# The step loop of five engines: 33 written-out steps against a loop of two steps with 14 passes

## The chip, the core and the metric

The kernel runs on one core of a Trainium2 chip. The core has a matrix engine (PE; its weight loads are listed as PEld), a vector engine (DVE), a scalar engine (ACT), GpSimd (POOL) and a sync engine (SP) that here issues all data transfers. Each of the five has its own instruction stream, and they meet only at semaphores. The metric is the time of one execution in microseconds (us), the median over repeated runs.

## The reference

One layer over 4096 frames of width 1024. The input is normalised, projected by one matrix, and the columns go to two groups of heads that end in one output projection:

```python
h = rmsnorm(x, pre_norm_w[l])
proj = jnp.einsum('bsd,de->bse', h, w_in[l])
(qa, ka, va, za, ba, aa, qb, kb, vb, zb) = jnp.split(proj, IN_OFFSETS, axis=-1)
qkv = jax.nn.silu(causal_depthwise_conv(jnp.concatenate([qa, ka, va], axis=-1), conv_w[l]))
o_a = gated_deltanet(q, k, v, aa, ba, ...)        # 4 heads x 128, state carried over chunks of 64
o_a = rmsnorm(o_a, dn_out_norm_w[l]) * jax.nn.silu(za)
o_b = sliding_window_sink_attention(rope(qb), rope(kb), vb, sw_sinks[l])   # 8 query, 2 kv heads x 64
o_b = o_b * jax.nn.silu(zb)
y = jnp.einsum('bse,ed->bsd', jnp.concatenate([o_a, o_b], axis=-1), w_out[l])
x = x + rmsnorm(y, post_norm_w[l])
```

The delta rule of group A is a recurrence over chunks. Inside a chunk it needs the inverse of a unit lower triangular matrix.

## The kernel before

The 4096 frames are cut into 32 tiles of 128 (`NT` is 32). The kernel works in steps t = 0 to 32. Step t projects tile t (`proj`), mixes tile m = t - 1 (`mix`: delta rule, attention, output projection) and normalises and turns tile t + 1 (`prep`). So step 0 has no mixing, step 32 has nothing but mixing, and steps 1 to 31 are alike except that step 31 prepares nothing and step 1 has special cases for m = 0.

Every engine has a block of its own with a function `step(t, p, mix, proj, prep)` that emits the instructions of that engine for one step; p is t % 2 and chooses between two banks and two buffers. `run_steps(eng, step)` calls it for all t. There is no scheduler: the order of each engine's stream is the order in which the code is written.

On PE the projection matmuls are cut into 26 pieces, and `fill(n)` (L373 for pieces of 24 matmuls of 128 columns, L380 for wider ones) puts n of them between the pieces of the mixing, so that PE has work while others prepare the next operand. The inverse is built in six levels (`level_p`, `level_t`, L395, L406 and L412), each a round trip PE, DVE (`couple` L901, `update` L907), ACT (`copy_u` L655), PE. A step ends on PE with the second half of the output projection (L558, 24 matmuls of 512 columns) and starts with L435, L439, L445, L449, a fill of 72 matmuls, and L388.

On DVE the step holds among others the short convolution (`convolve`, L817 and L819, four operations for each of four taps and three groups) with the small operations of the decay gate put between them (`gates`, L853 to L887), and at its start `finish` (L1106), which scales the output of the tile before. On ACT `conv_tanh` (L623) stands ahead of `copy_u` of level 4. POOL rotates the queries (`rotate` L1198 and L1200, and L1233) and adds the residual (L1259). SP issues four transfers a step (L318, L321, L327, L329).

A wait is `done(eng, event, tile)`: the engine waits until the semaphore of the event has reached tile + 1, or tile * per + at + 1 for an event with several counts in a step (`Nth`). One of an instruction's waits rides on the instruction; any more go to a semaphore instruction of the engine's sequencer ahead of it, which the trace lists under L72 as EVENT_SEMAPHORE. The code accepts an expression in place of a number for t: all tests of `first` and of negative tiles ask `isinstance(m, int)`, and `bass.ds` takes an address that is computed.

In the kernel before, t is a Python number in every step, so all 33 steps stand in each stream one behind the other.

Of the kernel before, what the change touches and what calls it, by code (L numbers as in the profile page):

```python
# [74 lines left out]
def build(nc, x, pre_norm_w, w_in, conv_w, dn_a_log, dn_dt_bias, dn_out_norm_w, sw_sinks, w_out,  # L75
# [3 lines left out]
    NT = SEQ // TOK  # L79
# [4 lines left out]
    with ExitStack() as ctx:  # L84
# [193 lines left out]

        def run_steps(eng, step):

            for t in range(NT + 1):
                step(t, t % 2, t > 0, t < NT, t < NT - 1)


        @block.sync
        def _(sp):
# [27 lines left out]
            def step(t, p, mix, proj, prep):  # L314
# [7 lines left out]
                if mix:  # L322
# [6 lines left out]
                    sp.dma_start(out[0, bass.ds(m * TOK, TOK), :], y_out[:, :]).then_inc(stored, 16)  # L329

            run_steps(sp, step)
            sp.wait_ge(stored, NT * 16)


        @block.tensor
        def _(pe):
# [243 lines left out]
            turn_x(0)  # L580
            pe.wait_ge(w_lo_ready, 2 * NC)
            run_steps(pe, step)


        @block.scalar
        def _(act):
# [167 lines left out]
            for c in range(NC):  # L754
                act.wait_ge(w_loaded[c], 64)
                for part in range(2):
                    r = slice(COLS // 2 * part, COLS // 2 * part + COLS // 2)
                    if c and part == 0:
                        act.wait_ge(w_lo_ready, 2 * c - 1)
                    f(w_half[:, c, 0, r], w_raw[:, c + 1, r], ACT.Identity, scale=row_scale[:, c:c + 1]).then_inc(  # L760
                        w_hi_ready, 1)
            run_steps(act, step)


# [557 lines left out]
```

## Time and profile before

| what | value |
|---|---|
| median of 3 runs | 2502.64 us (2501.93 to 2506.53) |
| profiled execution, its own time | 2501.93 us |
| its span, first to last instruction | 2500.1 us |
| PE busy | 94% of the span |
| DVE busy | 66% |
| ACT and POOL busy | 30% and 23% |
| mean granted clock of PE | 0.993 of full speed |
| instruction fetch, queues q8 and q14 | 216 packets with 3.54 MB, and 64 with 0.52 MB |

The busy share of an engine is an average over the whole span. The set-up, in which PE waits for the weights, takes about the first 92 us; 33 steps follow. The queue q8 carries 16 KB packets and q14 8 KB packets: they bring the instructions themselves to the engines. An instruction takes 64 bytes.

### The profile page before, as it was taken

Reading aid. Unit: us, or ns where it says so; the run is one execution under the profiler, and the core shown is the slowest. Engines: PE = TensorE matmul, PEld = TensorE weight load, DVE = VectorE, ACT = ScalarE, POOL = GpSimd, SP = SyncE. Lnnn points to the kernel's source line nnn. Section 1 sums busy time; section 2 is a strip of 40 time slices with the busy share of each in tenths; the row PEclk is TensorE's granted clock in tenths of the full one; section 3 lists DMA queues with packets and bytes.
Section 4 is the critical chain, followed back from the end, with each engine's and each line's share of the span. In section 5 each row is a group of like instructions: output and inputs, shape, how many; then the busy total and the mean of one; then the engine's idle time right before and its main releaser. Section 6 shows DMA issues by size and latency. Waiting matters only on the chain.

```text
span 2500.1 us, 63526 instructions
## 1 busy us (share of the span) xinstructions
PE 2350.8 (94%) x27393; PEld 2041.1 (82%) x27393; DVE 1639.6 (66%) x4489; ACT 744.5 (30%) x1816; POOL 574.0 (23%) x746
## 2 busy tenths in 40 slices
PE   0589999999999999999999999999999999999996
PEld 0488888888888888888888888888888888888875
DVE  5876666666666666666666666666666666666663
ACT  1533332322332232333233233223233323223321
POOL 0112222222222222222222222222222222222221
PEclk9999999999999999999999999999999999999997
DMA  7000000000000000000000000000000000000000
GB/s 302 19 20 28 28 22 7 28 28 28 28 28 2 28 28 28 28 28 23 6 28 28 28 28 28 2 28 28 28 28 28 22 8 28 28 28 28 20 2 26
DMA packets 26330, 75.35 MB, mean 30 GB/s; under 512 B 5129, under 2 KB 9538, under 8 KB 25026
## 3 DMA queue, kind: packets, MB, share of 16 engines
q1 hardware_dynamic: 26050, 71.29, 8.3%
q8 instruction: 216, 3.54, 0.6%
q14 instruction: 64, 0.52, 0.1%
HBM read 54.50 MB, written 16.78 MB: 29 GB/s over the span
## 4 chain that ended last, share of the span: by engine, by line
PE 87%; DVE 9%; ACT 2%; issue 1%; DMA 1%; SPq 0%; POOLq 0%; POOL 0%; DVEq 0%; ACTq 0%
PE bank L373 30%; PE bank L558 13%; PE bank L395 11%; PE bank L380 10%; PE bank L388 8%; DVE qkv L819 4%; PE bank L412 3%; PE bank L526 2%; PE bank L492 2%; DVE w_raw L1156 1%; PE bank L513 1%; PE bank L351 1%; PE bank L435 1%; ACT inv_u L655 1%; PE bank L406 1%
## 5 line engine op out<-in xcount | busy, mean ns | idle before, releaser
L373 PE MATMUL bank<-xt_half,w_raw 128*128 128x128 f16 x15360 | 933.5, 220 | 54.4 <-DVE w_raw L1156 53.9
L373 PEld LDWEIGHTS bank<-xt_half,w_raw 128*128 128x128 f16 x15360 | 897.3, 98 | 60.8 <-DVE w_raw L1156 54.1
L819 DVE SCALAR_TENSOR_TENSOR qkv<-conv_in,cols,qkv 128x128 f32<-128x128 f32 x1152 | 409.3, 397 | 3.5
L380 PE MATMUL bank<-w_raw,xt_half 128*128 128x264 f16 (+1 forms) x1536 | 282.9, 328 | 0.0
L655 ACT ACTIVATE inv_u<-bank 128x512 f32<-128x512 f32 x160 | 95.0, 594 | 458.1 <-PE bank L412 458.1
L380 PEld LDWEIGHTS bank<-w_raw,xt_half 128*128 128x128 f16 x1536 | 148.8, 101 | 76.7 <-issue 5.3
L395 PEld LDWEIGHTS bank<-prod,inv_u 128*128 128x128 f32 x1280 | 161.5, 193 | 47.5 <-DVE prod L901 36.8
L395 PE MATMUL bank<-prod,inv_u 128*128 128x64 f32 x1280 | 165.8, 273 | 32.8 <-ACT inv_u L655 32.0
L907 DVE TENSOR_TENSOR inv_t<-inv_t,bank 128x256 f32<-128x256 f32 x160 | 67.4, 421 | 191.0 <-PE bank L395 191.0
L1216 POOL TENSOR_TENSOR shared<-shared,small 128x1024 f32<-128x1024 f32 x32 | 60.7, 1898 | 569.2 <-DVE small L1009 569.2
L395 PEld LDWEIGHTS bank<-inv_t,mt 128*128 128x128 f32 x1280 | 161.0, 192 | 17.2 <-issue 5.7
L558 PE MATMUL bank<-w_o,inv_t 128*128 128x512 f16 x768 | 172.7, 382 | 2.1 <-DVE inv_t L1092 2.1
L623 ACT ACTIVATE tanh_c<-qkv 128x512 f32<-128x512 f32 x96 | 60.5, 630 | 377.1 <-DVE qkv L819 377.1
L558 PE MATMUL bank<-w_o,out_b_half 128*128 128x512 f16 x768 | 171.0, 379 | 0.0
L395 PE MATMUL bank<-inv_t,mt 128*128 128x64 f32 x1280 | 166.5, 273 | 1.7 <-DVE inv_t L907 1.7
L901 DVE TENSOR_TENSOR prod<-bank,masks 128x256 f32<-128x256 f32 x160 | 67.0, 419 | 140.7 <-PE bank L395 140.7
L558 PEld LDWEIGHTS bank<-w_o,inv_t 128*128 128x128 f16 x768 | 74.2, 98 | 86.7 <-DVE inv_t L1092 2.4
L558 PEld LDWEIGHTS bank<-w_o,out_b_half 128*128 128x128 f16 x768 | 73.9, 98 | 83.0
L834 DVE SCALAR_TENSOR_TENSOR w_raw<-tanh_z,bank 128x512 f32<-128x512 f32 x64 | 43.7, 683 | 121.2 <-ACT tanh_z L632 121.2
L1249 POOL TENSOR_TENSOR small<-small 128x1 f32<-128x1 f32 x32 | 6.2, 193 | 430.5 <-ACT prod L747 430.5
L1198 POOL TENSOR_TENSOR q_rot<-shared,rot_tab 128x512 f32<-128x512 f32 x32 | 40.6, 1268 | 262.5 <-ACT shared L711 262.5
L412 PE MATMUL bank<-c,inv_t 128*128 128x128 f32 x640 | 100.1, 280 | 0.0
(204 smaller groups left out, 3638.8 us busy)
## 6 DMA issues: line engine op xcount, KB each, us to landing
x_in<-in_x_dram SPq DMA_DIRECT2D x32, 512.0 KB, 4.4
y_out<-in_x_dram SPq DMA_DIRECT2D x32, 512.0 KB, 4.2
out_dram<-y_out SPq DMA_DIRECT2D x32, 512.0 KB, 3.0
w_raw<-in_w_in_dram SPq DMA_DIRECT2D x8, 1024.0 KB, 13.3
w_o<-in_w_out_dram SPq DMA_DIRECT2D x8, 512.0 KB, 13.5
w_raw<-in_w_in_dram SPq DMA_DIRECT2D x8, 384.0 KB, 12.1
w_raw<-in_w_in_dram SPq DMA_DIRECT2D x8, 256.0 KB, 13.3
rot_tab<-in_rotary_dram SPq DMA_DIRECT2D x32, 64.0 KB, 4.1
```

The lines of the kernel that those rows point to most:

```text
L373: last = mm(dst[:, 128 * b:128 * b + 128], w_half[:, c, ws, col:col + 128], xt_half[:, xs, c, :], start=(c == 0 and ws + xs == 0), stop=(c ...
L380: last = mm(dst[:, 0:n_col], xt_half[:, xs, c, :], w_half[:, c, ws, col:col + n_col], start=(c == 0 and ws + xs == 0), stop=(c == NC - 1 a ...
L388: last = mm(bank[b][:, 128 * h:128 * h + 128], lhs[:, h, :], right[:, h, :] if len(right.shape) == 3 else right, start=start, stop=stop)
L395: last = mm(bank[b][0:parts, at + 64 * h:at + 64 * h + 64], lhs[:, h, 0:parts], right[:, h, :, :], start=True, stop=True)
L412: last = nc.tensor.transpose(heads(3)[:, h, :], inv_t[:, h, :], ident)
L558: last = mm(bank[4 + n][:, :], src[:, xs, i, :], w_out_half(c)[:, ws, 512 * n:512 * n + 512], start=(begin and i == 0 and xs + ws == 0), s ...
L623: f(tanh_c[:, :], qkv[:, 4 * g:4 * g + 4, :].rearrange("p h n -> p (h n)"), ACT.Tanh, scale=0.5).then_inc(tanh_c_ready[g], 1)
L655: f(inv_u[:, :, :], heads(3), ACT.Copy).then_inc(u_ready[lv].sem, 1)
L819: last = v.scalar_tensor_tensor(dst, conv_in[:, b, i:i + TOK], tap, dst, ALU.mult, ALU.add)
L901: v.tensor_tensor(halves(prod[:, :, :], lv, 0), packed(2, 0, lv), mask_halves(masks[:, lv, :], lv, 0), ALU.mult).then_inc(p_ready[lv].sem, 1)
L907: v.tensor_tensor(dst, dst, packed(2, 256, lv), ALU.subtract).then_inc(t_ready[lv].sem, 1)
L1216: g.tensor_tensor(soft[:, :, :], soft[:, :, :], bc(row_sum, 128), ALU.mult).then_inc(soft_ready, 1)
```

## The change

`run_steps` no longer writes out every step. Steps 0 and 1 stand in front, then comes a hardware loop whose body holds two steps (t = 2i + 2 and t = 2i + 3, for i = 0 to 13), and steps 30, 31 and 32 stand behind it. Each of the five engines gets a loop of its own, with its own counter; the engines meet at semaphores alone, as before, and nothing else joins them at the end of a pass. In the body, t is an expression in the counter. The tile to wait for, and the address of a transfer, are then computed by instructions of the engine's sequencer (REGISTER_ALU, and ISA for several fused into one), and each pass ends with a compare-and-branch. Line numbers behind `run_steps` grow by 6.

```diff
         def run_steps(eng, step):
 
-            for t in range(NT + 1):
-                step(t, t % 2, t > 0, t < NT, t < NT - 1)
+            step(0, 0, False, True, True)
+            step(1, 1, True, True, True)
+            with eng.Fori(0, NT // 2 - 2) as i:
+                step(i * 2 + 2, 0, True, True, True)
+                step(i * 2 + 3, 1, True, True, True)
+            step(NT - 2, 0, True, True, True)
+            step(NT - 1, 1, True, True, False)
+            step(NT, 0, True, False, False)
```

PE, the end of a step and the start of the next, as it stands before (w_o and c are the output weights and the constants, names in brackets are the semaphores waited for):

```order
L351 MATMUL bank<-masks,shared 128x128 [waits xl_ready]
L351 MATMUL bank<-masks,shared 128x128 x7
L558 MATMUL bank<-w_o,inv_t 128x512 [waits out_a_ready]
L558 MATMUL bank<-w_o,inv_t 128x512 x23
L435 MATMUL bank<-c,small 128x128 [waits state_ready,g_ready]
L435 MATMUL bank<-c,small 128x128 x3
L439 MATMUL bank<-small,c 128x4 [waits out_a_ready]
L445 MATMUL bank<-c,qkv 128x128 [waits w_ready,o_ready,xt_ready,qkv_ready1]
```

PE after the change, the end of the loop's body (L283 is the loop):

```order
L357 MATMUL bank<-masks,shared 128x128 [waits xl_ready]
L357 MATMUL bank<-masks,shared 128x128 x7
L564 MATMUL bank<-w_o,inv_t 128x512 [waits out_a_ready]
L564 MATMUL bank<-w_o,inv_t 128x512 x23
L283 REGISTER_ALU
L283 COMPARE_AND_BRANCH
```

And its head, to which that branch goes:

```order
L283 ISA
L72 REGISTER_ALU [waits g_ready]
L441 MATMUL bank<-c,small 128x128 [waits state_ready]
L441 MATMUL bank<-c,small 128x128 x3
L445 MATMUL bank<-small,c 128x4 [waits out_a_ready]
L72 REGISTER_ALU [waits qkv_ready1]
L451 MATMUL bank<-c,qkv 128x128 [waits o_ready,w_ready,xt_ready]
```

The matmuls and their order are the same; between two passes stand one addition, the branch, one fused register instruction and two more that compute the tile to wait for and take over a wait.

DVE between the updates of level 4 and level 5, before (qkv is the convolution's output, small the gate's values, inv_t the inverse):

```order
L907 TENSOR_TENSOR inv_t<-inv_t,bank 128x16x16 [waits tp_turn]
L819 SCALAR_TENSOR_TENSOR qkv<-conv_in,cols,qkv 128x128 [waits conv_link]
L858 TENSOR_SCALAR small<-small 128x4 [waits soft_exp_ready]
L859 TENSOR_SCALAR small<-small 128x4
L819 SCALAR_TENSOR_TENSOR qkv<-conv_in,cols,qkv 128x128
L862 RECIPROCAL small<-small 128x4 [waits gate_link]
L819 SCALAR_TENSOR_TENSOR qkv<-conv_in,cols,qkv 128x128
L865 TENSOR_TENSOR small<-small 128x4 [waits gate_link]
L819 SCALAR_TENSOR_TENSOR qkv<-conv_in,cols,qkv 128x128
L868 TENSOR_TENSOR small<-small 128x4 [waits gate_link]
L901 TENSOR_TENSOR prod<-bank,masks 128x8x32 [waits p_turn]
```

The same stretch after the change:

```order
L818 REGISTER_ALU
L825 SCALAR_TENSOR_TENSOR qkv<-conv_in,cols,qkv 128x128 [waits conv_link]
L864 TENSOR_SCALAR small<-small 128x4 [waits soft_exp_ready]
L865 TENSOR_SCALAR small<-small 128x4
L825 SCALAR_TENSOR_TENSOR qkv<-conv_in,cols,qkv 128x128
L855 REGISTER_ALU
L868 RECIPROCAL small<-small 128x4 [waits gate_link]
L825 SCALAR_TENSOR_TENSOR qkv<-conv_in,cols,qkv 128x128
L855 REGISTER_ALU
L871 TENSOR_TENSOR small<-small 128x4 [waits gate_link]
L825 SCALAR_TENSOR_TENSOR qkv<-conv_in,cols,qkv 128x128
L855 REGISTER_ALU
```

Five register instructions have come in (the fifth, L70, stands ahead of the level 5 `couple`), and no operation of the engine has moved.

## Rows read from the trace of the kernel before

**Rows 1.** The page: span, busy time and share, instruction-fetch queues (packets, MB, share).
```profile
span 2500.1 us, 63526 instructions
PE 2350.8 (94%) x27393; PEld 2041.1 (82%) x27393; DVE 1639.6 (66%) x4489; ACT 744.5 (30%) x1816; POOL 574.0 (23%) x746
...
q8 instruction: 216, 3.54, 0.6%
q14 instruction: 64, 0.52, 0.1%
```

**Rows 2.** Windows: stretch, length, busy us of each engine, granted clock (PEclk), DMA.
```profile
core 0: us, PE busy (x) PEld busy (x) DVE busy (x) ACT busy (x) POOL busy (x), PEclk, DMA share, GB/s
...
800.00:1400.00 600.00, 592.14 (x6928) 513.52 (x6926) 396.29 (x1130) 180.42 (x458) 144.63 (x187) 1.00 0.07 24
```

**Rows 3.** Waits of PE and PEld, 150 to 2430 us: total us, times, longest.
```profile
PE bank L395 <- ACT inv_u L655: 30.4, 31, 1.0
...
PEld bank L395 <- DVE prod L901: 34.9, 31, 1.1
```

**Rows 4.** Line L435, first matmul of a step: counts, durations, first and last start.
```profile
L435 PE MATMUL bank<-c,small x256: 272/275/328, 132.1 to 2430.5; 128*128 128x128 f32 x128
```

**Rows 5.** Timeline before that stall of PE: start, us, engine, operation [idle before].
```profile
1216.56 0.34 DVE L819 SCALAR_TENSOR_TENSOR qkv<-conv_in,cols,qkv 128x128 f32<-128x128 f32 x1
1216.62 1.40 POOL L1233 TENSOR_TENSOR q_rot<-q_rot,shared 128x512 f32<-128x512 f32 x1
...
1216.91 1.27 DVE L819 SCALAR_TENSOR_TENSOR qkv<-conv_in,cols,qkv 128x128 f32<-128x128 f32 x1
...
1218.54 0.63 ACT L623 ACTIVATE tanh_c<-qkv 128x512 f32<-128x512 f32 x1 [4.76 <-DVE qkv L819]
1219.08 0.58 ACT L655 ACTIVATE inv_u<-bank 128x512 f32<-128x512 f32 x1
...
1219.80 1.08 PE L395 MATMUL bank<-prod,inv_u 128*128 128x64 f32 x8 [0.98 <-ACT inv_u L655]
```

**Rows 6.** Timeline of PE over the border between two steps.
```profile
1246.13 2.75 PE L558 MATMUL bank<-w_o,inv_t 128*128 128x512 f16 x12
1248.72 1.05 PE L435 MATMUL bank<-c,small 128*128 128x128 f32 x8
...
1254.68 2.00 PE L388 MATMUL bank<-qkv 128*128 128x128 f32 x16
```

**Rows 7.** Line L72 (waits of sequencers): 1244.5 to 1245.2, then 1258.5 to 1259 us.
```profile
L72 PEldq EVENT_SEMAPHORE  x1: 51/51/51, 1244.9 to 1244.9; - x1
...
L72 PEldq EVENT_SEMAPHORE  x2: 51/51/51, 1258.6 to 1258.9; - x2
```

**Rows 8.** Timeline of PE behind the later of those waits.
```profile
1259.63 0.61 PE L466 MATMUL bank<-c,q_rot 128*128 128x128 f32 x4
```

**Rows 9.** Transfers L329 and L318, us from issue to landing.
```profile
DMA to landing us min/median/max: 2.6/3.0/4.5
...
DMA to landing us min/median/max: 3.7/4.4/5.9
```

**Rows 10.** Timeline of DVE over the same border of steps.
```profile
1250.03 0.69 DVE L828 SCALAR_TENSOR_TENSOR qkv<-tanh_c,qkv 128x512 f32<-128x512 f32 x1 [0.70 <-ACT tanh_c L623]
1250.64 0.15 DVE L914 COPY small<-bank 128x4 f32<-128x4 f32 x1
...
1252.35 1.41 DVE L1106 SCALAR_TENSOR_TENSOR shared<-bank,small,w_raw 128x512 f32<-128x512 f32 x2 [0.26 <-POOL small L1253]
```

**Rows 11.** Idle stretches of PE in step 1, and windows with the granted clock there.
```profile
137.80 1.08 PE L445 MATMUL bank<-c,qkv 128*128 128x128 f32 x4 [4.50 <-DVE xt_half L786]
...
148.40 0.66 PE L459 MATMUL bank<-c,qkv 128*128 128x128 f32 x4 [1.43 <-DVE small L916]
...
135.60:142.50 6.90, 4.70 (x36) 4.67 (x37) 6.25 (x20) 0.73 (x3) 0.00 (x0) 0.51 0.01 2
142.50:150.00 7.50, 6.07 (x87) 5.87 (x85) 5.71 (x12) 3.60 (x7) 0.00 (x0) 1.00 0.12 20
```

## The prediction, as it was made before the changed kernel ran

> **What bounds the kernel now.** I read the page's busy times first. PE is busy 94% of the span, DVE 66% [rows 1]. The windows tell whether that holds inside the steps: from 800 to 1400 us PE is busy 592.14 of 600 us at full clock, DVE 396.29 [rows 2]. PE is the bound. The waits of PE say what the missing 8 us are: in 31 steps it stands still once, 0.98 us or so each time, 30.4 us in all, until ACT's `copy_u` is done [rows 3]. The first matmul of a step starts at 132.1 in step 1 and, as the last of a group of eight, at 2430.5 in step 32 [rows 4], so a step takes (2430.5 - 132.1) / 31 = 74.1 us and a pass of the new loop, two steps, about 148 us. Only what makes PE wait, or its own stream longer, can change the time by much.
>
> That one stall has a cause that matters below. PE at 1219.80 waits for ACT's `copy_u` at 1219.08, which stands behind ACT's tanh at 1218.54, which waits for the convolution on DVE. There, one tap takes 1.27 us where its neighbour takes 0.34; the long one lies beside POOL's rotation of 1216.62, 1.40 us long, and ends just after it [rows 5].
>
> **The change part by part.** No engine operation is added, removed or moved. Of 33 steps, 28 run in the loop. What is new is sequencer work of two kinds.
>
> *The branch back.* There are 14 passes, so 13 jumps back on every engine. PE's loop body is long. The page has 27393 matmuls and as many weight loads for 33 steps [rows 1], some 1700 instructions a step with its waits, 64 bytes each, so two steps are about 3400 instructions or 218 KB. Fetching comes in packets of 16 KB: 216 of them cover the stream [rows 1]. No row shows a jump out of what has been fetched. I assume that its target must be fetched anew. The price of one fetch, X: q8 takes 0.6% of 16 engines' span for 216 packets, so 0.006 x 16 x 2500.1 / 216 = 1.1 us a packet; that is the lower bound. A transfer of 512 KB, from issue to landing, takes 2.6 to 4.5 us, median 3.0, and another kind up to 5.9 [rows 9]; that is the upper bound. I take 3.0, the median of the nearest row.
>
> What does PE do meanwhile? Its sequencer runs ahead of the array. In the step at 1248.72 the first matmul is L435, and the semaphore wait that stands directly before it in the stream was passed at 1244.9 [rows 6, 7]. So the sequencer crosses the border of the steps 3.8 us before the array gets there, with 2.75 us for 12 matmuls of L558 behind 1246.13 as part of what is queued [rows 6]. The compare-and-branch of the changed kernel will stand exactly there. A fetch of 3.0 us then ends before the queue is empty: cost 0. With X at 1.1 also 0; with 5.9, 2.1 us x 13 = 27 us. If the queue covers nothing, 3.0 x 13 = 39 us. After the jump the lead must be built up again; by 1258.6 and 1259.63 the lead of an ordinary stretch is 1.0 us [rows 7, 8], short against 148 us, so I add 0.1 us a pass, 1 us in all, bounds 0 and 4.
>
> The Trainium skill, "Runtime: NRT & Kernel Launch", section "Instruction fetch mechanics", says that a taken branch whose target is not in the fetched window stalls until the page has come, and for that reason prefers full unrolling. It states the stall, and what it would cost here if the array felt it whole is the second rival below. By the same page PE's buffer is 128 KB, less than the 218 KB. The skill's "Advanced Engine Details and Errata", section "Engine Queue Depths", gives PE a queue of 64; the lead above is 3.8 us of matmuls of 2.75 / 12 = 0.23 us, 17 matmuls with their 17 loads, so the trace shows about half of that, and I go by the trace.
>
> DVE jumps too. It ends its step at 1250.03 + 0.69 and starts the next at 1250.64 [rows 10], 1.9 us behind PE's border. Its queue is shorter and its lead here isn't shown; cover from 0 to 3 us. It has 1254.68 - (1252.35 + 1.41) = 0.92 us to spare: `finish` frees the bank that L388 of PE needs [rows 6, 10]. If seven operations of 0.34 us [rows 5] are queued ahead of its jump, that is 2.4 us, and with the spare time its fetch of 3.0 us is covered: 0, an estimate. Without any cover: 2.1 x 13 = 27 us. ACT and POOL, busy 30% and 23% [rows 1], have short bodies and long idle stretches: 0. SP has five or six instructions for a step of 74 us, stands waiting for the residual (`post_ready`) most of it, and a transfer has landed after 5.9 us at most [rows 9]; a load of the next tile that is some us late is not missed: 0.
>
> *Register instructions.* Counted in the order of the changed kernel, a pass has 28 on PE, 86 on DVE, 22 on ACT, 23 on POOL and 12 on SP. No row times one. The nearest is a semaphore instruction, 51 ns on PE [rows 7]. All exposed on PE this is 28 x 14 x 0.051 = 20 us, the upper bound; the lower is 0, since PE's sequencer leads by 1.0 us even after a fill [rows 7, 8] and regains it in each fill. I take 0. On DVE only the stretch of [rows 5] lies on the path: five a step. There each is followed by an operation that waits for one which ended during the tap between them, so the computation lies beside a tap of 0.34 us, and the long tap ends with POOL and not with DVE. All exposed: 5 x 28 x 0.051 = 7 us; I take 0.05 us a step, 1.4 us. POOL's rotation holds the long tap, so what delays it delays PE one to one; its register instruction is computed while the multiplications before it run: 0.
>
> Sum against the profiled execution, 2501.93 us: 0 + 1 + 0 + 1.4, and nothing gained, is 2504.3. The median of the runs shown lies 0.7 us above that execution, so 2505.
>
> **The rivals.**
> 1. *The array feels the fetch*, because the sequencer must empty PE's queue before it jumps, because X is over 3.8 us or two pages come one after the other, or because DVE lacks cover. For it: the body is far larger than a packet, and DVE has but 0.92 us to spare. Against it: the lead of 3.8 us. Place: PE idle ahead of L441 (L435 now) once a pass. From 3.8 us of fetch on it decides. Two pages: (6.0 - 3.8) x 13 = 29 us, 2531. Everything exposed: 39 us, 2541 bare and 2544 with the small terms. This is the rival on the slower side, and the rule named above would give its 39 us.
> 2. *Register instructions cost*: both upper bounds are 27 us; half of it, 14 us, gives 2516. For it: DVE has 86 a pass. Against it: the leads.
> 3. *The clock falls*. After an idle stretch of 4.50 us the granted clock was 0.51 over 6.9 us; after one of 1.43 us it stayed at full [rows 11]. If a pass brings the first, PE loses some 3.4 us more each time: 13 x (3.0 + 3.4) = 83 us, 2587. It needs a fetch of 7 or 8 us that the queue doesn't cover enough.
> 4. *Faster*: POOL and DVE meet otherwise. If the rotation comes earlier against the taps, or the tap later, PE's stall of 0.98 us shrinks; all of it in 28 steps would be 27 us, 2475, half of it 2488. Nothing in the change pulls POOL forward; after a jump the engines start with other distances, yet within a few operations they wait for each other as before.
>
> **How the numbers follow.** A measurement of this kernel can tell about 0.2%, 5 us, from no change. Forecast, all hidden: 0.52, its own range 2500 to 2509. Rival 1: 0.30. Rival 2: 0.12. Rival 3: 0.02. Faster: 0.04. The predicted time is that of the forecast, 2505. The range goes from 2500, which leaves the faster case out, up to 2544, where the exposed fetch ends; beyond it stay the clock and the largest fetches, below it nearly all of rivals 1 and 2. Within 0.2% I put 0.46 of the forecast and 0.02 of rival 2, 0.48; slower 0.04 + 0.30 + 0.10 + 0.02 = 0.46; faster 0.06.
>
> **What would show it.** Forecast: in a window of 600 us inside the loop PE is busy about 592 us as before; no idle of PE ahead of L441 over 0.3 us; PE's one stall a step stays near 1.0 us. Rival 1: 13 idle stretches of 1 us or more, 148 us apart, on PE at L441, or at L388's new line behind DVE's `finish`, marked "issue" where the profile sees no releaser. Rival 2: idle spread over every step, more in L395's stall, with the same count of fetches. Rival 3: a mean clock below 0.98. The count of q8 packets should stay near 216 if each pass fetches its body again; if it falls to some 40 (the stream as now written, about 10,000 instructions, in packets of 256), the body was kept, and my reason for the jump's price is wrong though its cost is 0. The prediction is wrong if a pass takes over 0.4 us more than two steps did.

## The result: slower by 2.4%, and the profile after

The changed kernel took 2563.34 us in the median of four executions (2559.67 to 2566.13), the kernel before 2502.28. The ratio is 1.0244 with the interval [1.023, 1.0256]. That is 61 us slower, above the forecast of 2505 and above the upper end of the range, 2544. The slower side is the one that rival 1 describes, and of its three reasons two meet on DVE: it lacks cover, and two fetches come one after the other.

The page of the changed kernel answers to [rows 1]: span and count of instructions, busy times, the two queues that fetch instructions, and the shares of the chain that ended last.

```profile
span 2562.6 us, 65999 instructions
PE 2370.1 (92%) x27393; PEld 2055.3 (80%) x27393; DVE 1646.1 (64%) x4489; ACT 746.6 (29%) x1816; POOL 573.2 (22%) x746
...
q8 instruction: 236, 3.87, 0.6%
q14 instruction: 80, 0.66, 0.1%
...
PE 80%; DVE 11%; issue 6%; ACT 2%; DMA 1%; SPq 0%; DVEq 0%; POOLq 0%; POOL 0%; ACTq 0%
```

The same 27393 matmuls are there, and PE is busy 19.3 us longer with them (2370.1 against 2350.8). The span grew by 62.5 us, so the other 43.2 us are idle time of PE. Matmuls that take longer and are not more in number point to the clock; nearly all of the idle time has one place, as the waits of PE from 230 to 2300 us show (waited for, us in total, times, longest):

```profile
PE bank L394 <- DVE shared L1112: 41.4, 13, 3.5
PE bank L401 <- ACT inv_u L661: 26.6, 27, 1.0
```

The second row is the stall of [rows 3], unchanged: 1.0 us a step. The first is new. It comes 13 times, once for each jump back, 3.2 us each, and it is the place that the prediction named with 0.92 us to spare: `finish` on DVE (L1112) frees the bank for the first L394. In the windows, inside the loop and then around one border of passes, the columns are those of [rows 2]:

```profile
800.00:1400.00 600.00, 579.89 (x6743) 503.26 (x6743) 385.20 (x1083) 173.74 (x439) 141.54 (x181) 0.99 0.07 24
...
1134.00:1138.00 4.00, 2.38 (x16) 2.38 (x17) 3.96 (x5) 0.73 (x2) 2.27 (x1) 0.84 0.00 0
1138.00:1142.00 4.00, 4.00 (x50) 3.94 (x50) 3.79 (x12) 0.60 (x1) 1.10 (x2) 0.73 0.73 269
```

PE has lost 12 us of 600, and behind the stall the granted clock is below full: 0.84, then 0.73. Windows of 15 us behind each of the 13 stalls give the same picture for eight of them (0.89 in six, 0.77 in two) and 1.00 for the other five.

Now the border itself. First the sequencers, at L283 (the loop), with duration in ns and start; "q" behind an engine's name is its sequencer:

```profile
L283 PEldq COMPARE_BRANCH  x1: 3590/3590/3590, 1122.4 to 1122.4; - x1
L283 PEldq FUSED_REGOPS  x1: 50/50/50, 1126.0 to 1126.0; - x1
L283 ACTq COMPARE_BRANCH  x1: 45/45/45, 1126.9 to 1126.9; - x1
L283 ACTq FUSED_REGOPS  x1: 50/50/50, 1127.1 to 1127.1; - x1
L283 DVEq COMPARE_BRANCH  x1: 63/63/63, 1127.5 to 1127.5; - x1
L283 DVEq FUSED_REGOPS  x1: 63/63/63, 1130.3 to 1130.3; - x1
```

Branch and fused register instruction follow each other in the stream, so the time between them is the jump. On PE it takes 3.6 us and is recorded in the branch; on DVE it takes 2.8 us, recorded as a gap; on ACT, whose body is short, 0.2 us. Then the two engines over the same border, DVE first (start, us, operation, idle before and its releaser):

```profile
1127.46 0.69 DVE L834 SCALAR_TENSOR_TENSOR qkv<-tanh_c,qkv 128x512 f32<-128x512 f32 x1 [0.69 <-ACT tanh_c L629]
1130.49 0.16 DVE L920 COPY small<-bank 128x4 f32<-128x4 f32 x1 [2.35 <-issue]
1132.85 0.16 DVE L922 COPY small<-bank 128x4 f32<-128x4 f32 x1 [2.19 <-issue]
...
1134.17 1.40 DVE L1112 SCALAR_TENSOR_TENSOR shared<-bank,small,w_raw 128x512 f32<-128x512 f32 x2
...
1126.23 1.15 PE L441 MATMUL bank<-c,small 128*128 128x128 f32 x8
...
1128.27 4.18 PE L379 MATMUL bank<-xt_half,w_raw 128*128 128x128 f16 x72
1135.62 2.78 PE L394 MATMUL bank<-qkv 128*128 128x128 f32 x16 [3.17 <-DVE shared L1112]
```

PE starts its new pass at 1126.23 with no idle time, though its own jump took 3.6 us: the queue covered it. DVE's branch, at 1127.5, comes within 0.1 us after its last operation of the body, L834, has started. That operation had waited 0.69 us for ACT. Nothing is queued behind it, so only its own 0.69 us cover the jump and DVE stands still for the other 2.35 us. Behind L920, the third instruction of the body, it stands still again. The queue q14 shows two packets at this border: one starts 1.0 us after the branch and one 3.4 us after it, and in all 13 passes these two come 1.0 to 1.1 and 3.4 to 3.7 us after it. Before, L828, L914 and `finish` stood close together [rows 10]. L1112 ends late, PE waits 3.17 us, and its sixteen L394 matmuls take 2.78 us where they took 2.00 [rows 6].

### The profile page after: what moved, and what is told of

Its sections match the earlier page's. It is cut to its first block, busy times and chain, and to the rows that moved or that the text cites. A ratio compares the mean times of both kernels' runs of the same rounds, so it can differ in the third digit from the quotient of the medians.

```text
span 2562.6 us, 65999 instructions
## 1 busy us (share of the span) xinstructions
PE 2370.1 (92%) x27393; PEld 2055.3 (80%) x27393; DVE 1646.1 (64%) x4489; ACT 746.6 (29%) x1816; POOL 573.2 (22%) x746
## 4 chain that ended last, share of the span: by engine, by line
PE 80%; DVE 11%; issue 6%; ACT 2%; DMA 1%; SPq 0%; DVEq 0%; POOLq 0%; POOL 0%; ACTq 0%
PE bank L379 28%; PE bank L401 11%; PE bank L564 10%; PE bank L386 10%; PE bank L394 8%; DVE qkv L825 4%; PE bank L418 2%; PE bank L532 2%; PE bank L498 2%; DVE w_raw L1162 1%; PE bank L357 1%; PE bank L519 1%; ACT inv_u L661 1%; PE bank L412 1%; DVE small L864 1%
## 5 line engine op out<-in xcount | busy, mean ns | idle before, releaser
L564 PE MATMUL bank<-w_o,inv_t 128*128 128x512 f16 x768 | 172.7, 382 | 2.2 <-DVE inv_t L1098 2.2
L564 PE MATMUL bank<-w_o,out_b_half 128*128 128x512 f16 x768 | 171.0, 379 | 0.0
L564 PEld LDWEIGHTS bank<-w_o,inv_t 128*128 128x128 f16 x768 | 74.2, 98 | 86.7 <-DVE inv_t L1098 2.4
L564 PEld LDWEIGHTS bank<-w_o,out_b_half 128*128 128x128 f16 x768 | 73.8, 98 | 83.1
L840 DVE SCALAR_TENSOR_TENSOR w_raw<-tanh_z,bank 128x512 f32<-128x512 f32 x64 | 43.7, 683 | 121.1 <-ACT tanh_z L638 121.1
L394 PE MATMUL bank<-qkv 128*128 128x128 f32 x512 | 73.8, 304 | 44.1 <-DVE shared L1112 44.1
L394 PEld LDWEIGHTS bank<-qkv 128*128 128x128 f32 x512 | 67.8, 213 | 46.6 <-DVE shared L1112 46.6
```

The lines of the kernel that those rows point to most:

```text
L394: last = mm(bank[b][:, 128 * h:128 * h + 128], lhs[:, h, :], right[:, h, :] if len(right.shape) == 3 else right, start=start, stop=stop)
L564: last = mm(bank[4 + n][:, :], src[:, xs, i, :], w_out_half(c)[:, ws, 512 * n:512 * n + 512], start=(begin and i == 0 and xs + ws == 0), s ...
```

## The experiments

All ratios are against the kernel before, run on the same chip.

### The loop on DVE alone, and on all engines but DVE

```
+            if eng not in looped:
+                for t in range(NT + 1):
+                    step(t, t % 2, t > 0, t < NT, t < NT - 1)
+                return
```

In the first kernel `looped` holds only DVE, in the second SyncE, TensorE, ScalarE and GpSimd.

> Loop on DVE alone; PE, ACT, POOL and SP have all 33 steps written out. Theory A (DVE's jump back: its page of instructions is fetched anew, and because the head of the loop lies 3 instructions before the end of a page the next page is fetched behind it, 2.8 + 2.3 us, of which DVE covers nothing; PE then stands still about 3.2 us a pass at L394 and loses clock): all of the change's 61 us, 2558 to 2565. Rival R (register instructions and jumps of all engines together): about the share of DVE's 86 of 171 register instructions a pass, 2530.

> The complement: loops on PE, ACT, POOL and SP, DVE written out. Theory A: 2502 to 2507, PE's own jump of 3.5 us is covered by its queue of matmuls (idle at L441 under 0.5 us a pass), no idle before L394. Rival R: about 2530. Rival P (PE's jump itself costs the 4.7 us a pass): 2560.

With the loop on DVE alone: 2567.23 us (2561.78 to 2568.91), 1.0245 [1.0226, 1.0263], 2 us above the range expected. Its waits:

```profile
PE bank L400 <- DVE shared L1118: 43.3, 13, 3.7
...
DVE small L926 <- issue: 31.7, 13, 2.7
DVE small L928 <- issue: 27.0, 13, 2.3
```

The whole loss is there, with all other engines written out. With the loop on all but DVE: 2507.41 us (2503.3 to 2510.42), 1.0013 [1.0002, 1.0024].

```profile
PE bank L407 <- ACT inv_u L667: 27.5, 28, 1.0
PE bank L447 <- issue: 0.4, 2, 0.2
...
L289 PEldq COMPARE_BRANCH  x14: 83/3692/3855, 358.0 to 2281.9; - x14
```

PE's jump takes 3.7 us in the median (the shortest of the 14, 83 ns, is the one that isn't taken), and the array loses 0.4 us by it in the whole run. So PE's cover is real and only DVE's loop costs. What is left, 3 us by the ratio and 5 by the medians, is also the price of the register instructions on four engines at most.

### Another place in the packets: eight small operations ahead of DVE's loop

DVE stands still twice, 2.35 us ahead of L920 and 2.19 us ahead of L922, both marked "issue". The loop's head lies three instructions before the end of an 8 KB packet of its stream (counted from the written instructions, 128 to a packet), and the trace agrees: the fused register instruction, one more under L72 and L920 run, and then comes the stop. If that is why the second stop comes, eight more instructions ahead of the loop, which put the head near the start of a packet, must take it away and leave the first.

```
             v.memset(halo[:, :, :], 0.0)
+            for k in range(8):
+                v.memset(qkv[:, 0, k:k + 1], 0.0)
```

> As changed, with eight one-column memsets on DVE in the set-up, under 1 us of work there, which move the head of DVE's loop from 3 instructions before the end of a fetched page to 5 behind its start. Theory A: the second fetch (2.3 us a pass, idle before L922) goes; the first, 2.8 us before L920, stays; PE's stall at L394 falls from 3.2 to about 0.9 us a pass and the clock stays up: 2512 to 2520. If the position in the page has no part in it (rival R, or one fetch whose length is fixed): 2563 as before.

Measured: 2523.27 us (2520.68 to 2528.51), 1.0078 [1.0058, 1.0098]. Lines are two further down, so L922 here is L920 of the changed kernel:

```profile
PE bank L394 <- DVE shared L1114: 12.1, 13, 1.1
PE bank L401 <- ACT inv_u L661: 27.5, 28, 1.0
...
DVE small L922 <- issue: 31.2, 13, 2.5
```

The first stop stays at 31.2 us and the second is gone, with it 40 of the 61 us. PE's wait falls from 3.2 to 0.9 us, that is by the 2.2 us of the second stop. The time is 3 us above the range expected, so the verdict is on the mechanism and not on the last microseconds. The clock's part went too: the core's mean granted clock is 0.991, after 0.987 in the changed kernel and 0.993 before. None of its 13 stalls of 0.9 us made the clock fall (1.00 in the 15 us behind each), where eight of the 13 stalls of 3.2 us did.

### Four steps in the body

```
-            with eng.Fori(0, NT // 2 - 2) as i:
-                step(i * 2 + 2, 0, True, True, True)
-                step(i * 2 + 3, 1, True, True, True)
+            with eng.Fori(0, (NT // 2 - 2) // 2) as i:
+                for k in range(4):
+                    step(i * 4 + 2 + k, k % 2, True, True, True)
```

> As changed, but four steps in the body of every engine and 7 passes: 6 jumps back where there were 13, as many register instructions a step. Head of the loop at the same place. Theory A (cost goes with the number of jumps): 61 x 6/13 = 28 us, 2530. Rival R (cost goes with register instructions a step): 2560 to 2565.

Measured: 2538.77 us (2534.41 to 2540.8), 1.0136 [1.0118, 1.0154].

```profile
PE bank L394 <- DVE shared L1112: 19.0, 6, 3.5
...
L441 PE MATMUL bank<-c,small x256: 272/275/371, 132.0 to 2463.1; 128*128 128x128 f32 x128
...
DVE small L920 <- issue: 14.9, 6, 2.6
DVE small L922 <- issue: 12.6, 6, 2.2
```

Six jumps, 19.0 us of waiting, again 3.2 us each: the loss goes by jumps, not by steps. It came out 9 us above what was expected. From the first matmuls of step 1 to those of step 32 (L441 here, L435 in [rows 4]) this kernel is 32.7 us longer than the kernel before; with six jumps that is 5.4 us each, of which 3.2 are the wait. The rest is nearly all the clock, and it explains the miss: here it fell behind all six stalls (0.89 in five windows of 15 us, 0.77 in one), in the changed kernel behind eight of 13. The steps with no jump in them take 73.87 to 74.14 us between their first matmuls, where steps 2 to 30 of the kernel before take 73.87; register instructions, which these steps have in full, cost next to nothing.

### The same loop, with DVE's border in another place

If DVE's jump costs only because nothing covers it, it must be free where DVE would be idle anyway. In the changed kernel DVE waits 3.8 us for ACT's tanh ahead of the first `gate` of its step (L840). The step is cut there in two parts for DVE alone; the other engines keep their border.

```
+            step(2, 0, True, True, True, 'a')
+            with dve.Fori(0, NT // 2 - 2) as i:
+                step(i * 2 + 2, 0, True, True, True, 'b')
+                step(i * 2 + 3, 1, True, True, True)
+                step(i * 2 + 4, 0, True, True, True, 'a')
+            step(NT - 2, 0, True, True, True, 'b')
```

> Loops on all five engines, with DVE's border moved inside its step: its body now begins ahead of the gate operation (L834 in the kernel before), where DVE stands idle 4.0 us for ACT and PE, and not at the start of the step. The other four as in the changed kernel. Theory A: DVE's jump of 2.8 us lies in that idle time, no second page comes close behind (about 80 instructions to its end), PE's stall at L394 is gone: 2503 to 2508. If a jump of DVE costs wherever it stands: 2520 to 2560.

Measured: 2504.72 us (2501.82 to 2511.82), 1.0008 [0.9996, 1.002], no different from the kernel before. The sequencer, DVE's timeline and PE's waits:

```profile
L1194 DVEq COMPARE_BRANCH  x1: 63/63/63, 1114.6 to 1114.6; - x1
L1194 DVEq FUSED_REGOPS  x1: 63/63/63, 1118.0 to 1118.0; - x1
...
1114.62 0.68 DVE L970 TENSOR_TENSOR w_raw<-bank,small 128x512 f32<-128x512 f32 x1
1119.13 0.69 DVE L840 SCALAR_TENSOR_TENSOR w_raw<-tanh_z,bank 128x512 f32<-128x512 f32 x1 [3.83 <-ACT tanh_z L638]
...
PE bank L401 <- ACT inv_u L661: 27.6, 28, 1.0
```

The jump takes 3.4 us here, from 1114.6 to 1118.0, and 3.35 to 3.99 us over the 13. All but the 0.7 us beside L970 lies inside the 3.83 us in which L840 waits for ACT. PE is left with the one stall that it had before. This is the loop as the change wanted it, at no measurable cost. The branch again stands at the start of the last operation ahead of it, L970, though that row has no bracket: the operation before it, L968, must wait for the result of L966, and that holds the sequencer just as well.

### What a jump of PE costs with less cover: three kernels

PE alone is looped, and its border is moved away from the L564 matmuls: first ahead of L466's transposes, where its sequencer has 1.0 us of lead [rows 7, 8].

```
+                if part != 'b':
...
+                if part == 'a':
+                    return
                 done(pe, q_rot_ready, m)
```

> Loop on PE alone, its border moved to behind a fill of 48 matmuls of 128 columns (ahead of L466 of the kernel before), where PE's sequencer leads the array by 1.0 us and not by 3.8. Theory A (PE's jump takes 3.6 us of its sequencer and costs what the queue doesn't cover): 2.6 us a pass of idle PE, 34 us, and up to 17 us more if the clock falls behind such a stall: 2536 to 2553. If PE's jump is harmless by itself: 2503 to 2508.

Measured: 2568.09 us (2566.38 to 2577.84), 1.0255 [1.0233, 1.0277]; slower, but beyond the 2536 to 2553 expected, with 3.9 us of idle time a pass and not 2.6.

```profile
PE bank L481 <- issue: 51.2, 13, 4.4
...
L600 PEldq COMPARE_BRANCH  x14: 83/4777/5147, 371.5 to 2367.8; - x14
...
1141.00:1144.00 3.00, 0.95 (x18) 0.78 (x14) 1.95 (x4) 0.00 (x0) 0.00 (x0) 1.00 0.87 242
```

The same jump takes 4.8 us here instead of 3.6. The last line, a window at such a border, shows the DMA engines busy 87% of the time: the transfers of 512 KB run there. One reading was that the fetch stands behind them. It was tested with the border ahead of the wait for `rhs_ready`, where no transfer runs.

> Loop on PE alone, as e7_pe_rotated, with the border at another place with a short lead: behind the last fill of 24 matmuls of 128 columns in the inverse's levels, ahead of the first product with inv_u (L388, ahead of w_mm_ready), some 22 us before the end of the step, where no 512 KB transfers run. In e7_pe_rotated the jump took 4.8 us of the sequencer and PE stood idle 3.9 us a pass. Theory T (its page waited behind SP's transfers, whose share was 0.87 there): the jump takes 3.5 us again and PE's idle is 3.5 less the lead of 1.0 to 1.3, 2.2 to 2.5 us a pass, 29 to 33 us, with the clock's share 2531 to 2550. Rival (a jump behind a short lead costs 3.9 wherever it stands): 2553 to 2570.

```profile
PE bank L400 <- issue: 47.5, 13, 4.1
...
L601 PEldq COMPARE_BRANCH  x14: 83/4451/4837, 412.5 to 2401.0; - x14
...
1023.00:1031.00 8.00, 4.27 (x62) 3.96 (x60) 2.45 (x10) 3.12 (x5) 1.33 (x3) 1.00 0.04 6
```

Measured: 2573.78 us (2571.87 to 2578.56), 1.0284 [1.0267, 1.0301], where 2531 to 2550 was expected. With the DMA engines at 4% the jump still takes 4.5 us. So transfers cannot be the only cause of a long jump. The records of the fetch queue offer another reading: a packet that by its place continues the stream in a straight line, and that the jump then makes useless, starts between 0.03 us before the branch and 0.75 us after it (in the kernel ahead of this one 1.7 to 2.0 us before it). The target's packet starts 1.0 to 1.25 us after the branch and takes 1.6 to 2.2 us, where it takes 0.9 to 1.4 in the changed kernel. If the two packets hold each other up, 48 small transposes in PE's set-up, which move every later instruction against the packets, must shorten the jump.

```
+            for _ in range(48):
+                nc.tensor.transpose(bank[2][:, 0:57], rows, ident[0:57, 0:57])
             nc.tensor.transpose(bank[2][:, 0:57], rows, ident[0:57, 0:57]).then_inc(cols_t, 1)
```

> As e12_pe_rotated2, with 48 more small transposes on PE in the set-up (96 instructions), which shift PE's loop against the 16 KB packets of its instructions. In e12_pe_rotated2 the branch stood beside the end of a packet's instructions, so that a packet was requested within 0.5 us of the branch, and the jump took 4.45 us. If that request delays the target's packet: the jump takes 3.5 us, PE's idle is 3.5 less 0.8, 2.7 us a pass, and the kernel is 12 to 16 us faster than e12_pe_rotated2, 2556 to 2562. If the place in the packets has no part in it: 4.45 us and 2574.

```profile
PE bank L402 <- issue: 36.6, 13, 3.1
PE bank L387 <- issue: 3.3, 5, 0.8
...
L603 PEldq COMPARE_BRANCH  x14: 83/3455/3925, 417.0 to 2393.4; - x14
```

Measured: 2566.01 us (2565.19 to 2566.08), 1.0247 [1.023, 1.0264], some 4 us above what was expected. The jump is back at 3.5 us, with the useless packet starting 3.0 to 3.3 us ahead of the branch and the target's taking 0.9 to 1.2 us again, and PE's idle time at the border falls from 3.7 to 2.8 us a pass. The second row is new: in five passes PE stands still once more, 6 us after the branch and for up to 0.8 us, so the other place in the packets costs something of its own, 3.3 us. So a packet under way at the branch adds a microsecond, and where a jump's 3.5 us meet a lead of 0.7 us, the engine loses the difference.

The 4.8 us of the first of these kernels look different. Its early packet was over before the branch, and the target's took no longer than elsewhere (1.0 to 1.2 us), but it started only 1.4 to 2.8 us after the branch. DVE's jump in the kernel with its border moved shows the same beside the same transfers (DMA engines busy 87% of the first 2 us), with no packet of its own queue in the 4 us before: the target's packet started 1.5 to 2.1 us after the branch, where 1.0 is usual without transfers, and the jump took 3.4 to 4.0 us and not 2.8. So the transfers are the likely cause of that part; no run took them away alone.

### The stall that was there before

PE stands still 0.98 us a step because ACT's `copy_u` waits behind a tanh, and that for a tap of DVE which lasts as long as POOL's rotation [rows 5]. Two edits of the kernel before, alone and together: on ACT, `copy_u(4)` goes ahead of the tanh; on POOL, the rotation waits until the convolution of the third group is done.

```
-                    conv_tanh(t, 2)
                 if mix:
                     copy_u(4)
+                if proj:
+                    conv_tanh(t, 2)
...
                     done(pool, q_raw_ready, t)
+                    done(pool, conv_ready[2], t)
```

> The kernel before, all steps written out, with one swap on ACT: copy_u of level 4 ahead of the tanh of the third group, so that it no longer waits for DVE's long tap. PE's stall of 0.98 us a step is then set by DVE's couple of level 5 (ends at 1218.92, 0.9 before PE's start): it shrinks to about 0.1 to 0.3 us, 20 to 28 us less, 2475 to 2483. If that stall was not set by ACT: 2502.

> The kernel before with POOL's added wait alone (rotation of the queries behind DVE's convolution of the third group), without ACT's swap. The long tap shrinks by about 0.9 us, so ACT's tanh and copy_u come earlier by as much and PE's stall of 0.98 us nearly goes: 2473 to 2480. If the collision only moves on and holds DVE elsewhere on the path: 2490 to 2503.

> As e8_act_swap, and POOL's rotation of the queries also waits until DVE's convolution of the third group is done, so that POOL's operations no longer lie beside those taps. The long tap of 1.27 us falls to 0.34, couple of level 5 comes some 1.3 us earlier, PE's stall is 0: 2470 to 2476. If the rotation now holds up DVE in the next stretch (update of level 5 and the taps behind it), the gain over e8_act_swap is lost: 2480 or more.

| kernel | us | ratio and interval |
|---|---|---|
| ACT's order | 2476.96 (2476.69 to 2477.52) | 0.9893 [0.9873, 0.9914] |
| POOL's wait | 2467.29 (2462.5 to 2471.42) | 0.9853 [0.9834, 0.9871] |
| both | 2466.9 (2463.03 to 2468.67) | 0.9856 [0.9834, 0.9877] |

POOL's wait alone beats both kernels, by 1.5% the one before. It came out 6 us below its range, and both edits together 3 us below theirs. The taps of the kernel with POOL's wait over the whole run, its window inside the steps, its line of busy times, and a stretch of its timeline:

```profile
L819 DVE SCALAR_TENSOR_TENSOR qkv<-conv_in,cols,qkv x1152: 319/345/774, 116.1 to 2394.5; 128x128 f32<-128x128 f32 x192
...
800.00:1400.00 600.00, 600.00 (x7108) 524.31 (x7106) 398.87 (x1131) 183.42 (x460) 149.36 (x186) 1.00 0.08 26
...
PE 2346.4 (95%) x27393; PEld 2041.1 (83%) x27393; DVE 1630.3 (66%) x4489; ACT 751.6 (30%) x1816; POOL 584.1 (24%) x746
...
1201.20 1.27 POOL L1198 TENSOR_TENSOR q_rot<-shared,rot_tab 128x512 f32<-128x512 f32 x1 [11.19 <-issue]
...
1201.89 1.13 DVE L828 SCALAR_TENSOR_TENSOR qkv<-tanh_c,qkv 128x512 f32<-128x512 f32 x1
```

The longest tap is 0.77 us where it was 1.27 or more, and PE isn't idle for a moment in 600 us. The collision itself is not gone, it has moved: the rotation now lies beside L828, which takes 1.13 us where it took 0.69 [rows 10], and there PE does not wait for it. A step takes 72.71 us instead of 73.87, which is 1.16 us and so more than the stall of 0.98. Most of the difference stands in PE's busy time, 4.4 us less in 32 steps. The same step time with both edits says that ACT's order adds nothing once the tap is short; alone, it lets `copy_u` past the tanh, and a wait of 0.2 us a step for DVE is left, 4.3 us in 28 steps.

### The loop with both of these and DVE's border moved

> Loops on all five engines with DVE's border in its idle time (e5_dve_rotated), and ACT's swap and POOL's wait of e10_both. Theory A: loops add 1 to 5 us to e10_both (2466.9), so 2467 to 2472. If the smaller slack makes the jumps felt: 2480 or more.

Measured: 2470.26 us (2465.71 to 2473.59), 0.9865 [0.9848, 0.9883]. The only row of PE's waits inside the loop:

```profile
PE bank L441 <- issue: 0.4, 2, 0.2
```

With the stall of each step gone, DVE's and PE's jumps are still covered: the looped kernel lies 3 us above the one with the POOL edit alone, inside the range expected and within the executions' scatter.

## Why the prediction failed, step by step

**The step that failed is DVE's cover.** The prediction put seven operations of 0.34 us ahead of DVE's jump, 2.4 us, added the 0.92 us to spare, and so priced a fetch of 3.0 us at 0, calling it an estimate. The row that contradicts it was at hand: the last operation of the body is L828 [rows 10], and its bracket says that it waits 0.70 us for ACT. DVE had nothing left to do at the border but that operation. In the changed kernel the branch follows within 0.1 us of its start, so of 2.8 us of jump none is covered by a queue. DVE's sequencer does run ahead over operations whose waits are met: in the same step the register instruction L818, which stands behind four L823 in the stream, is computed at 1121.4, and those four start between 1122.4 and 1123.0. At the border L834's wait seems to have held it.

**Two fetches in series were weighed only for PE.** The second stop of DVE, 2.2 us, is what makes the 0.92 us to spare too little by far. The two idle times ahead of L920 and L922 are 2.35 + 2.19 = 4.5 us. Less the 0.26 us for which `finish` waited for POOL before [rows 10], and less what was to spare, that is 3.4 us: L394 starts 9.4 us behind the first matmul of the step and not 6.0. The profile counts 3.2 of them as idle, in 13 passes 41.4 us. With one fetch the same kernel would be at 2523 and inside the range. The prediction had such a sum, "3.0 x 13 = 39 us" for everything exposed, but as the price of PE's jump.

**The clock was left at full.** Rival 3 brought it in only with a stall such as the 4.50 us of [rows 11]. Here 3.2 us did it in eight of 13 passes. The busy times show it best: 19.3 us more for the same matmuls. Together with 43.2 us of idle time this is the whole of the 62.5 us. A pass without a fall is 3.1 to 3.7 us longer, one with a fall about 5.1, the two with a longer fall 6.2 and 6.5. It was the prediction's own sum that missed this: its top of 2544 has all fetches exposed at full clock, and these 19 us are what lies between that and 2563.

**PE's jump** was priced at 0, and this held. Its lead was read at 3.8 us [rows 6, 7], and the jump takes 3.5 to 3.7 us. That X was 3.0 in the forecast and 3.5 in fact left the margin thin, 0.2 us or so, and no row gives the array more than 0.5 us of loss in a whole run. The three kernels with the border elsewhere show what this cover is worth: 2.8 to 3.9 us a pass.

**Refilling the lead** (1 us) and **register instructions** (1.4 us) were about right: the kernel with all loops but DVE's is 3 to 5 us slower, and the steps without a jump keep their 73.87 us within 0.3. DVE's share can be read from the kernel with its loop alone: the stall of each step is still 1.0 us there (26.6 us in 27 steps), so even the 1.4 us do not show. Rival 2 is out.

**ACT, POOL and SP** at 0: right, and for ACT there is a better reason than its idle time. It resumes 0.2 us after its branch, so its short body was evidently not fetched again.

**The count of packets** was forecast near 216 if the body is fetched anew, and some 40 if it is kept. It is 236, and q14 has 80 after 64: the long bodies are fetched in every pass. The Trainium skill, "Runtime: NRT & Kernel Launch", section "Instruction fetch mechanics", prefers full unrolling because of the stall at a taken branch. The trace agrees that the stall is there, on PE and on DVE, and still there with DVE's border moved (3.4 us). By that preference the loop should cost wherever it stands; it does with DVE's border at its first place, and does not once the border is moved (1.0008 [0.9996, 1.002]).

**The signs named in advance** worked for the diagnosis: L394 behind DVE's `finish`, 13 times, a pass apart, and "issue" where no releaser is seen, are what rival 1 asked for. The mean clock, 0.987, did not go below the 0.98 that was to announce rival 3, and yet the clock took 19 us. That bound was set for 83 us and was too coarse for a quarter of it.

## What to carry to other kernels

A loop costs on each engine what that engine's queue does not cover of the jump, so it is read engine by engine: look at the last operations ahead of the branch, and if one of them waits, for another engine (its row has a bracket) or for a result of its own engine, count as cover only what stands behind that wait. Each engine may have its border in another place; put it where the engine waits for somebody anyway, or behind its longest run of independent work, and look whether the head of the loop falls near the end of a fetched packet. And when a wait returns in every step, as the 0.98 us did here, follow it through the engines to an operation that lasts longer than its neighbours: one wait on POOL was worth more than any form of the loop.

## What the runs showed of the hardware that was not expected

- A taken branch out of what is held takes 3.5 us on PE's sequencer (3.5 to 3.7 in the medians of the kernels with their border behind L564) and 2.8 us on DVE, 3.4 to 4.0 with its border beside the 512 KB transfers. On ACT it takes 0.2 us. With the packet of the straight continuation under way at the branch it takes 4.5 us on PE.
- If the head of the loop lies three instructions before the end of a packet, a second stop of 2.2 us follows; eight instructions of padding took it away.
- DVE's branch came within 0.1 us after the start of the operation that had been waiting, while over operations whose waits were met its sequencer led by up to 1.6 us (at 1121.4 it had passed four L823 that start between 1122.4 and 1123.0). It looks as if the sequencer did not get past a waiting operation; this was not tested by itself.
- The granted clock fell behind eight of 13 idle stretches of 3.2 us and behind none of 0.9 us; sixteen matmuls of 2.00 us together then took 2.78.
- A tap of 0.34 us on DVE lasts 1.27 us beside a POOL operation of 1.40 us. Moving the POOL operation behind the taps gave 1.16 us a step, although L828 then took 1.13 us beside it and not 0.69. The stall that the trace had put down to it was 0.98 us; why PE is busy for less time without that stall, some 0.14 us a step, is open.
